# One of six modulation parts moves from the prompt attention to the projection

## The diff under test

`ADA_LAST` goes from 3 to 4. Part 3's eight steps are now computed behind the projection's tiles 5, 9, ..., 33, each loaded into the buffer of x (free by then) behind the step before it; the row is copied to a stretch of the V tiles' memory that is still empty. The attention keeps 12 steps at its units 0 to 12 (before 20 at units 0 to 21), and one turn in place of two. The load of the samples' constants goes behind the last of the stage's weight loads.

```diff
-    ADA_FIRST, ADA_LAST, ADA_NORM = 3, 3, 2
+    ADA_FIRST, ADA_LAST, ADA_NORM = 3, 4, 2
     NA1, NA2, NA3 = ADA_FIRST * ADA_STEPS, ADA_LAST * ADA_STEPS, NA - 4
...
     TILE_OF_STEP = {NA1 + i: 5 + i * 4 for i in range(NA2 - NA1)}
...
-    rows_of_tiles = {ADA_PARTS - 1: last_row}
+    rows_of_tiles = {ADA_PARTS - 1: last_row, ADA_FIRST: mem[:, tmV0 + 1024:tmV0 + 1536]}
...
     UNIT_OF_STEP = {NA2 + i: i * 9 // 8 for i in range(NF)}
...
-    TURN_AT = {10: ADA_LAST, 21: ADA_LAST + 1}
+    TURN_AT = {10: ADA_LAST}
...
         for a in range(NA2 + 4, NA3 + 1):
             sp.wait_ge(*pe_.at("ada", a - 4))
             ada_load(a)
-            if a == NA2 + 13:
-                sp.wait_ge(*dve_.at("sample_q"))
-                before_at = CONST["before"][0]
-                sp.dma_start(c_sample, i_["const"][:, CONST_P:before_at]).then_inc(sample_const, 16)
-                sp.dma_start(before_c, i_["const"][:, before_at:CONST_W]).then_inc(order_loaded, 16)
+        sp.wait_ge(*dve_.at("sample_q"))
+        before_at = CONST["before"][0]
+        sp.dma_start(c_sample, i_["const"][:, CONST_P:before_at]).then_inc(sample_const, 16)
+        sp.dma_start(before_c, i_["const"][:, before_at:CONST_W]).then_inc(order_loaded, 16)
...
             if u in TURN_AT:
-                if TURN_AT[u] == ADA_LAST + 1:
-                    pe.wait_ge(*dve_.at("am"))
-                    pe.wait_ge(*act_.at("cpt"))
                 ada_turn(TURN_AT[u])
```

## The program it belongs to

```python
def _layer(x, c, pos, mixer, w_ada, b_ada, norm1_g, w_in, ...):
    mod = jnp.einsum('bd,de->be', jax.nn.silu(c), w_ada) + b_ada      # D = 2048, w_ada is 2048 x 12288
    shift1, scale1, gate1, shift2, scale2, gate2 = jnp.split(mod[:, None, :], 6, axis=-1)
    h = _rmsnorm(x, norm1_g) * (1 + scale1) + shift1
    q_nsa, kv_nsa, g_nsa, q_dil, kv_dil, g_merge = _project(h, w_in, pos)
    o_nsa, o_dil, states = mixer(q_nsa, kv_nsa, g_nsa, q_dil, kv_dil)
    ...
    x = x + gate1 * mix
    h = _rmsnorm(x, norm2_g) * (1 + scale2) + shift2
    f = jax.nn.silu(jnp.einsum('btd,df->btf', h, w_gate)) * jnp.einsum('btd,df->btf', h, w_up)
    x = x + gate2 * jnp.einsum('btf,fd->btd', f, w_down)
```

## The kernel as it stood

| | |
|---|---|
| median of 3 runs | 1914.08 us (1913.1 to 1925.2) |
| profiled execution, its span | 1916.7 us |
| PE busy | 1847.8 us (96%) |
| DVE busy | 972.4 us (51%) |
| ACT busy | 750.2 us (39%) |
| DMA, mean over the span | 270 GB/s |
| chain that ended last | PE 89%, DMA 6%, DVE 4% |

### Its profile

One profiled execution on the slowest core, in us unless ns is written; L12 is line 12 of the kernel. 1 busy time (PEld: TensorE's weight loads), 2 busy tenths in 40 slices (PEclk: granted clock), 3 DMA queues, 4 the chain that ended last, 5 costly groups with the idle time before them and its releaser, 6 DMA issues.

```text
span 1916.7 us, 35711 instructions
## 1 busy us (share of the span) xinstructions
PE 1847.8 (96%) x15367; PEld 1699.5 (89%) x15367; DVE 972.4 (51%) x1620; ACT 750.2 (39%) x1102; POOL 59.2 (3%) x110
## 2 busy tenths in 40 slices
PE   7998999999999889999999989999999999999997
PEld 4555999999954657999999989999999999999996
DVE  3336556664368434544447674444444444745454
ACT  3336434344345433533334353333333333633332
POOL 0000000000000000000000000000000000000000
PEclk9999999999999898999999999999999999999998
DMA  9999667767699699978788767777778887788871
GB/s 389 404 424 366 218 181 194 184 179 190 211 423 401 226 374 300 311 219 273 219 273 286 264 215 272 272 271 263 263 263 269 271 272 240 239 291 269 288 270 45
DMA packets 343844, 516.66 MB, mean 270 GB/s; under 512 B 9041, under 2 KB 318713, under 8 KB 326953
## 3 DMA queue, kind: packets, MB, share of 16 engines
q1 hardware_dynamic: 323746, 371.69, 58.5%
q0 software_dynamic: 5248, 125.73, 16.6%
q10 hardware_dynamic: 14752, 17.83, 3.5%
HBM read 506.32 MB, written 101.07 MB: 317 GB/s over the span
## 4 chain that ended last, share of the span: by engine, by line
PE 89%; DMA 6%; DVE 4%; ACT 1%; issue 1%; SPq 0%; DVEq 0%; ACTq 0%
PE bank L1265 19%; PE bank L1266 19%; PE bank L1267 19%; PE bank L932 5%; PE bank L933 5%; PE bank L934 5%; DMA piece<-in_w_ada 4%; PE bank L823 3%; PE bank L860 2%; DMA mem<-in_cache_sel_kv,runs 1%; PE bank L849 1%; PE bank L1089 1%; PE bank L1160 1%; PE bank L982 1%; PE bank L790 1%
## 5 line engine op out<-in xcount | busy, mean ns | idle before, releaser
L1265 PE MATMUL bank<-piece,piece 128*128 128x264 f32 x3040 | 863.9, 284 | 0.9 <-DVE piece L2283 0.9
L1266 PE MATMUL bank<-piece,piece 128*128 128x264 f32 x3040 | 864.6, 284 | 0.0
L1267 PE MATMUL bank<-piece,piece 128*128 128x264 f32 x3040 | 863.1, 284 | 0.0
L2283 DVE TENSOR_TENSOR piece<-piece,piece 128x2048 fp32r<-128x2048 f32 (+2 forms) x216 | 440.8, 2053 | 471.6 <-ACT piece L1701 471.6
L1701 ACT CAST piece<-piece 128x2048 fp32r<-128x2048 f32 (+2 forms) x216 | 369.1, 1716 | 540.2 <-PE bank L1267 492.7
L1265 PEld LDWEIGHTS bank<-piece,piece 128*128 128x128 f32 x3040 | 572.2, 188 | 1.8 <-DVE piece L2283 1.6
L1267 PEld LDWEIGHTS bank<-piece,piece 128*128 128x128 f32 x3040 | 572.4, 188 | 0.0
L1266 PEld LDWEIGHTS bank<-piece,piece 128*128 128x128 f32 x3040 | 571.7, 188 | 0.0
L932 PE MATMUL bank<-piece,piece 128*128 128x264 f32 (+1 forms) x816 | 234.8, 288 | 0.0
L933 PE MATMUL bank<-piece,piece 128*128 128x264 f32 (+1 forms) x816 | 232.2, 285 | 0.0
L934 PE MATMUL bank<-piece,piece 128*128 128x264 f32 (+1 forms) x816 | 231.6, 284 | 0.0
(11 more groups left out here) (352 smaller groups left out, 1310.3 us busy)
## 6 DMA issues: line engine op xcount, KB each, us to landing
piece<-in_w_ada SPq DMA_DIRECT2D x48, 2048.0 KB, 14.0
out_s_dil<-in_cache_dil_kv POOLq DMA_DIRECT2D x64, 1023.5 KB, 6.4
piece<-in_w_in SPq DMA_DIRECT2D x50, 1024.0 KB, 5.7
piece<-in_w_gate SPq DMA_DIRECT2D x22, 2048.0 KB, 9.8
piece<-in_w_up SPq DMA_DIRECT2D x22, 2048.0 KB, 8.4
piece<-in_w_down SPq DMA_DIRECT2D x32, 1408.0 KB, 7.7
piece<-in_w_in SPq DMA_DIRECT2D x16, 2048.0 KB, 9.0
piece<-in_w_out SPq DMA_DIRECT2D x8, 2048.0 KB, 8.5
```

The source lines that it names most:

```text
L1265: mm(out, w_high[:, k, :], half_tile(x_high[k]), start=(start and k == first_tile), stop=False)
L1266: mm(out, w_high[:, k, :], half_tile(x_low[k]), start=False, stop=False)
L1267: last = mm(out, w_low[:, k, :], half_tile(x_high[k]), start=False, stop=(stop and k == len(x_high) - 1))
L2283: v.tensor_tensor(half_chunk(a, k_tiles, f, CW), raw, half_chunk(buffer, k_tiles).bitcast(F32), ALU.subtract)\
```

## Expected

The prediction took TensorE's own work to set the pace where the change acts. About 16 us more in the projection less 10 us back in the attention made it 6 us longer, 1920 us, within 1909 and 1933 us.

## Timing with the edit

Run time went up by 0.87%.

| | before | after |
|---|---|---|
| median of 5 runs each | 1917.88 us (1913.1 to 1925.2) | 1933.24 us (1929.86 to 1935.79) |
| ratio, 95% interval | | 1.0087 (1.0070 to 1.0105) |
| span of the profiled execution | 1916.7 us | 1934.0 us |
| start to the projection's first product | 201.9 us | 203.2 us |
| projection (first product to first score) | 315.3 us | 332.1 us |

The kernel is slower by 0.7 to 1.05%. The ratio is estimated from the single runs and is not the quotient of the two medians (1.0080). The spans differ by 17.3 us: 16.8 of them lie in the projection, the attention gives 0.8 back, the parts behind it are the same, and the first stage, in which no instruction changed, ended 1.3 us later in this execution. Lines have moved: L823, L969 and L2163 of before are L822, L968 and L2159 now.

What follows compares the result with a forecast made beforehand.

Steps and rivals of the forecast that it cites:

- The projection, 16 us: Projection: eight steps of 1.92 us and a turn of about 0.6 us add about 16 us; their loads fit.
- The attention, 10 us back: Prompt attention: the same 16 us of TensorE work go away, but only 9 to 10 us come off the path.
- some 7 us between 580 and 620 us: Late attention, VectorE's idle time: at most 6 us can go from 580 to 600 us, at most 1.2 from 600 to 620.
- 2 to 3 us more behind that: Attention after 620 us: 2 to 3 us back, with the small DMA waits within that.
- this way, with a swing of 18 us: Late attention: TensorE, idle more often, is granted less clock; late units lose some 8 us instead of gaining 10, near 1938 us.

## Afterwards

### Why the prediction was wrong

The forecast was 1920 us, 6 us longer than before, with 1909 to 1933 as the range; 1933.24 us was measured, 15.4 us over the 1917.88 us of the kernel before. The forecast started from 1914.08 us, the median of three runs of that kernel, so some 4 of the 13 us between forecast and result are the starting point, and 9 are the change. The sum had two terms, 16 us more in the projection and 9 to 10 us back in the attention.

**The projection, 16 us: right.** It was said that TensorE has no idle time there, that eight steps of 1.92 us and a turn lengthen it by their own time, and that the loads fit. The stage went from 315.3 to 332.1 us, 16.8 us, and TensorE waited for no load in it. With each step cut to one short matmul and all loads left, it took 318.6 us: the price is TensorE's time, and the loads have at most 3.3 us of it.

**The attention, 10 us back: this step failed.** It gave back 0.8 us (133.4 to 132.6 us). The prediction took what VectorE is idle, some 7 us between 580 and 620 us, for time that goes when TensorE's late steps go, counted 2 to 3 us more behind that, and priced TensorE's remaining work at the clock that it had with the steps in place. Both halves missed.

From 577 to 619 us of the kernel before, VectorE was idle for 7.4 us: its longer waits were 2.5 us for ScalarE, 1.6 us for the samples' constants and 0.7 us for TensorE, and the rest are short gaps. In the changed kernel the same VectorE work took 40.4 us instead of 41.2, 0.9 us less and not 7. The waits for TensorE and ScalarE shrank from 3.2 to 0.9 us, but the wait for the constants, whose load the change puts behind the other loads, grew to 3.1 us, and the short gaps stayed. The low clock isn't the reason here as long as the constants hold VectorE: with eight dummy steps in the old places this stretch took 40.5 us at a clock of 0.96, as long as at the 0.79 of the changed kernel.

Behind that stretch the stage got 1.7 us longer, from 32.0 to 33.8 us, and not 2 to 3 shorter. Here it is the clock. TensorE, with less to do, was granted 0.73 and then 0.62, where it had 1.00 and 0.65 before; turns of 1.09 us took 1.97, and VectorE waited up to 2.55 us for scores. It is shown from both sides: eight dummy steps put back in their places, about 15 us of useless work, made this part 28.1 us and the whole attention 127.1, and half dummy steps to the stage's end made them 27.5 and 124.9 us. So the low clock costs the changed kernel some 6 us. I had named this way, with a swing of 18 us, from 10 us won to 8 us lost; the mechanism came, at about a third of that size.

The 0.8 us is what is left of three parts: 0.9 us won in the stretch from 577 us on, 1.7 us lost behind it, and 1.6 us won ahead of it, which was not forecast and whose cause stays open.

**What held the stage besides.** The half dummy steps win 8.5 us over the kernel before, near the 10 us of the forecast, but that is partly luck: 3.4 us of it come from the last 14.5 us of the stage, where the kernel before had a low clock too, and only 2.4 us from the stretch in which 7 were counted. There the constants' load is the next limit: in three kernels with dummy steps VectorE waited 3.4, 1.8 and 0.4 us for it, and the stretch took 40.5, 38.9 and 37.5 us. Loading the constants earlier without dummy work did not help, as the clock was lower (0.68) and the attention took 134.5 us.

**The main cause of the measured outcome:** 16.8 us of TensorE work moved onto a stage in which TensorE has no gap, and the stage that it left is only 0.8 us shorter. What it did there fell into time that VectorE's own chain and its waits for loads and ScalarE needed anyway, and it held TensorE's clock up over most of the stage; at the low clock the last 34 us are some 6 us longer than with the clock held. A step, with its share of the turn, cost about 2.1 us in the projection (16.8 / 8) and 0.1 us in the attention (0.8 / 8).

**The range** went to 1933 us, since the two terms were taken as likely to cancel in part; with the second at nothing the sum is 1914 + 16 = 1930 us, and that case deserved the middle of the range, not its upper end.

### What to carry to other kernels

Before work is moved off a stage, ask what paces that stage and what clock the engine will be granted without it: where TensorE's matmuls fell into the time that VectorE needed, they cost little and held the clock up, and taking out 16 us of them gave 0.8 us. The idle time of the pacing engine is no estimate of the gain until each of its waits is put down to what it waits for: of 7.4 us here 2.3 went with the steps, and 1.4 came back as a longer wait for a load. Work for TensorE was cheap in the stage where it has gaps and cost its full time in the one where it is at 100%, whatever the DMA share says: a stage with the DMA engines at 1.01 and TensorE waiting 1.7 us for them had no more than that to win back from its weights. When a part of a group of matmuls on different output rows is left out as a test, time what remains: one matmul took 1.05 us, the two groups of four 1.92 us.

### What the runs showed of the hardware

Work that does nothing shortened a stage: some 14 us of half dummy steps (14 of about 1 us) took the attention from 132.6 to 124.9 us, as the granted clock went from 0.84 to 0.99. Half the work at each unit to the stage's end held the clock at least as well as full steps at eight units (0.97), and in all nine runs (0.986 to 0.989 over a whole execution, where the full steps had 0.980 to 0.988). With the clock low, the scores of a unit took 2.08 us instead of 1.14, but in the changed kernel the stage grew only in its last 34 us. The Trainium skill, "TensorE: Matmul & The Clock Gate", section "HAM oscillation — how this bites in real kernels", tells of a TensorE that falls back to the low clock between bursts when it waits for loads. Here it fell back while it waited for VectorE and ScalarE, with the DMA share at 0.00 from 615 to 635 us.
